# A streaming encoder layer on Trainium2: sample tokens taken into neighbouring stages, and per-tile loads of 128 rows

## The chip, the core and the metric

The kernel runs on one core of a Trainium2 chip. The metric is the device time of one execution in microseconds; the time before is the median of three runs.

## What is computed

One layer of a hybrid encoder, for a prompt of 4096 frames and for 8 running sample streams of 16 frames each (128 sample frames in all). D is 1024. Half of the heads (group A, 8 heads of 64) run a gated delta rule over q, k, v that go through a causal convolution of 4 taps and SiLU; the other half (group B) attend to a band of 576 keys with a bias table. Everything is float32. Cut to what matters here:

```python
def _gated_delta_blocked(q, k, v, g, beta, s0):
    blen = min(CHUNK, t)                        # 64 frames of the prompt, 16 of a sample stream
    gc = jnp.cumsum(g, axis=-1)
    decay = jnp.exp(jnp.where(incl, gc[..., :, None] - gc[..., None, :], -jnp.inf))
    kk = jnp.einsum('bhnid,bhnjd->bhnij', k, k)
    lower = jnp.where(strict, beta[..., :, None] * kk * decay, 0.0) + jnp.eye(blen, dtype=f32)
    rhs = jnp.concatenate([v * beta[..., None], k * (beta * jnp.exp(gc))[..., None]], axis=-1)
    sol = lax.linalg.triangular_solve(lower, rhs, left_side=True, lower=True)
    u, w = sol[..., :dv], sol[..., dv:]
    qk = jnp.einsum('bhnid,bhnjd->bhnij', q, k) * decay
    q_dec, k_tail, g_tot = q * jnp.exp(gc)[..., None], k * jnp.exp(gc[..., -1:] - gc)[..., None], jnp.exp(gc[..., -1])
    def step(s, xs):
        v_new = u_c - jnp.einsum('bhld,bhde->bhle', w_c, s)
        o_c = jnp.einsum('bhld,bhde->bhle', qd_c, s) + jnp.einsum('bhij,bhje->bhie', qk_c, v_new)
        s = s * gt_c[..., None, None] + jnp.einsum('bhld,bhle->bhde', kt_c, v_new)
        return s, o_c

def _layer(...):
    proj = rms_norm(h, ln_g) @ w_in
    qkv_a, a_raw, b_raw, z_a, q_b, k_b, v_b, z_b = jnp.split(proj, split_at, axis=-1)
    xcat = jnp.concatenate([conv0, qkv_a], axis=1)
    conv = jax.nn.silu(sum(xcat[:, j:j + t] * conv_w[j] for j in range(CONV_W)))
    q_a, k_a, v_a = ...                         # q and k normed per head
    beta = jax.nn.sigmoid(b_raw)
    g = -jnp.exp(a_log) * jax.nn.softplus(a_raw + dt_bias)
    o_a, s_new = _gated_delta_blocked(q_a, k_a, v_a, g, beta, s0)
    o_a = rms_norm(o_a, gdn_norm_g).reshape(b, t, W_A) * jax.nn.silu(z_a)
    o_b = band attention over 64-frame chunks and the 8 before, bias by clipped distance
    h = h + jnp.concatenate([o_a, o_b * jax.nn.silu(z_b)], axis=-1) @ w_out
    return h + jax.nn.sigmoid(h @ w_ple_gate) * rms_norm(p_i @ w_ple_proj, ple_norm_g), ...
```

For the sample streams the convolution starts from three stored raw rows each (`state_conv`), the delta rule from stored states S (`state_gdn`, 8 streams x 8 heads x 64 x 64), and the attention bias is read from a table extended by its last entry.

## The kernel before, in words

The kernel is a row of stages, each with its own buffers and semaphores, with a barrier of all engines between two stages (`Phase.end`): project_a, project_b, sample_conv, delta, delta_sample, rel_table, attend, attend_sample, combine. Every engine's instructions stand in the order of the code; SyncE (SP) issues nearly all DMAs.

**project_a** norms x tile by tile (a tile is 128 frames; 32 of the prompt, the 33rd holds the sample frames), splits it into a high and a low part (`xT_hi`, `xT_lo`), and multiplies it by the columns of `w_in` for q, k, v and for the two gates of group A. The loop goes over blocks b of two tiles (256 columns); block 16 has the sample tile alone (128 columns). In a block, each of the 12 groups g of 128 output rows is 8 slices of the contraction times three matmuls (`matmul3`, lines 88 to 90: high x high, high x low, low x high), summed in PSUM `psG`. After the 12 groups come 24 more matmuls with 16 stationary columns for the decay and beta gates (`psAB`). VectorE convolves and turns psAB into decays (`decays(b)`), at the end of a block; ScalarE evacuates and does SiLU. For block 16 nothing is convolved: raw rows go to memory (`rawT_s`). q and k products of a block (`psK`, line 501) and the sums of squares (line 509: 4 matmuls of 32 columns in four column groups, 256 wide) are done during the next block.

**sample_conv** loads those raw rows and the stored rows, convolves them (48 VectorE operations, lines 1358 and 1360), stores the result in `qkvT` and the last rows in the outputs.

**delta** is the sequential delta rule over 32 tiles of two chunks. For each tile `load(t)` issues two loads of `sc` (rows of scales, the same 2 x 512 numbers for 64 partitions, broadcast by a zero stride), two of `UQ` (64 partitions x 4 KB) and one of `za`; `load_raw(x)` brings q, k, v of two tiles at once (`conv_T`). Six tiles of buffers (`BUFS`) are filled ahead. The q/k/v load is 1.5 MB for two tiles. The first VectorE operation of a tile is line 1778.

**delta_sample** does the delta rule of the sample streams at once: transposes and norms, NQ products, an inverse by three doubling levels, then the products of keys and queries with S (line 2027: the state of a stream is stationary, 32 matmuls of 16 columns for the keys and 32 for the queries), transposes of these, the new values, the state update (line 2045, eight matmuls; line 2169, sixteen additions), the outputs.

**rel_table** loads the bias table, extends it and stores it.

## Time before, and how to read its profile

| | us |
| --- | --- |
| median of three runs (lowest to highest) | 3799.37 (3775.93 to 3805.12) |
| the profiled execution, its own time | 3786.45 |
| its span, first to last instruction | 3784.6 |

So 1.9 us lie outside the span. The mean clock granted to TensorE was 0.953. The stages follow each other without overlap, so a stretch of the trace can be cut out for each, and what a stage loses or gains moves the end by as much. The stage boundaries (in us from the span's start) are 784.9, 1735.5, 1770.7, 2136.5, 2246.7 and 2250.7; the three last stages follow.

### The profile page before, as it was taken

The page shows a single profiled execution, that of the slowest core. Times are in us where ns is not written, and L with a number is a line of the kernel's source. Part 1 is how long each engine was busy: PE and PEld are TensorE (multiplying, and loading weights), DVE is VectorE, ACT ScalarE, POOL GpSimd, SP SyncE. Part 2 cuts the span into 40 slices and gives each one's busy share as a digit, 9 for nine tenths or more (in the row PEclk, how much of TensorE's full clock was granted, in tenths as well). Part 3 has the DMA queues.
Part 4 walks back from the last instruction along what each step waited for, and adds up shares of the span by engine and source line. Part 5 has one row for each costly group of instructions (what it writes and reads, how often), then busy time and mean ns, then how long its engine had stood idle before and what let it go on. Part 6 is the DMA issues. An engine that isn't in the chain of part 4 may idle for free. (4 is left out here: it accounts for less than half of the span.)

```text
span 3784.6 us, 68890 instructions
## 1 busy us (share of the span) xinstructions
PE 3476.5 (92%) x26734; PEld 2979.7 (79%) x26734; DVE 2118.8 (56%) x4012; ACT 1362.6 (36%) x2626; POOL 1028.3 (27%) x1315
## 2 busy tenths in 40 slices
PE   7999999969999999994788569999976999999999
PEld 7999999957877788883777557888865888888887
DVE  6777777638978776932334336666654323233232
ACT  5544554433223232111455406666643111111111
POOL 4222222148988444300577600000000000000000
PEclk9999999989999999996798869999988999999999
DMA  5333333345347444335988222222246111121210
GB/s 158 107 104 111 108 112 107 86 133 179 93 128 213 136 138 121 102 99 118 231 244 248 68 65 96 71 85 72 84 152 224 67 60 67 60 72 59 67 67 35
DMA packets 322211, 429.81 MB, mean 114 GB/s; under 512 B 188587, under 2 KB 206283, under 8 KB 317310
## 3 DMA queue, kind: packets, MB, share of 16 engines
q1 hardware_dynamic: 321926, 425.94, 38.0%
q8 instruction: 188, 3.08, 0.3%
q14 instruction: 97, 0.79, 0.1%
HBM read 268.23 MB, written 160.25 MB: 113 GB/s over the span
## 5 line engine op out<-in xcount | busy, mean ns | idle before, releaser
L88 PE MATMUL b_psP<-b_w_hi,b_xT_hi 128*128 128x512 f32 x1320 | 518.8, 393 | 47.1 <-DVE b_xT_lo L1188 30.1
L89 PE MATMUL b_psP<-b_w_lo,b_xT_hi 128*128 128x512 f32 x1320 | 516.6, 391 | 0.0
L90 PE MATMUL b_psP<-b_w_hi,b_xT_lo 128*128 128x512 f32 x1320 | 516.2, 391 | 0.0
L88 PE MATMUL a_psG<-a_xT_hi,a_w_hi 128*128 128x256 f32 (+1 forms) x1632 | 467.8, 287 | 10.3 <-DVE a_xT_lo L559 9.4
L90 PE MATMUL a_psG<-a_xT_hi,a_w_lo 128*128 128x256 f32 (+1 forms) x1632 | 459.6, 282 | 0.0
L89 PE MATMUL a_psG<-a_xT_lo,a_w_hi 128*128 128x256 f32 (+1 forms) x1632 | 459.5, 282 | 0.0
L88 PEld LDWEIGHTS b_psP<-b_w_hi,b_xT_hi 128*128 128x128 f32 x1320 | 249.6, 189 | 105.7 <-DVE b_xT_lo L1188 53.8
L88 PEld LDWEIGHTS a_psG<-a_xT_hi,a_w_hi 128*128 128x128 f32 x1632 | 309.3, 189 | 26.2 <-DVE a_xT_lo L559 9.8
L576 DVE SCALAR_TENSOR_TENSOR a_act<-a_raw,a_taps,a_act 128x256 f32<-128x256 f32 x576 | 308.6, 536 | 20.5
L90 PEld LDWEIGHTS a_psG<-a_xT_hi,a_w_lo 128*128 128x128 f32 x1632 | 309.6, 190 | 0.0
L89 PEld LDWEIGHTS a_psG<-a_xT_lo,a_w_hi 128*128 128x128 f32 x1632 | 309.5, 190 | 0.0
L90 PEld LDWEIGHTS b_psP<-b_w_hi,b_xT_lo 128*128 128x128 f32 x1320 | 249.6, 189 | 52.2
L89 PEld LDWEIGHTS b_psP<-b_w_lo,b_xT_hi 128*128 128x128 f32 x1320 | 249.6, 189 | 51.7
L3009 POOL TENSOR_SCALAR h_var<-h_ssq 128x1 f32<-128x1 f32 x33 | 6.3, 190 | 864.5 <-ACT h_squares L3041 864.5
L2538 DVE CUSTOM_DVE_ANT_0 f_neg<-f_score,f_bias 128x640 f32<-128x640 f32 (+4 forms) x256 | 192.4, 780 | 82.4 <-PE f_score L2438 54.2
L88 PE MATMUL h_psH<-h_w_hi,h_mT_hi 128*128 128x512 f32 x528 | 209.8, 397 | 4.9 <-DVE h_w_lo L107 4.9
L909 DVE TENSOR_TENSOR b_tmp_v<-b_M,b_col_v 128x62 f32<-128x62 f32 (+28 forms) x464 | 205.7, 484 | 3.6
L2357 ACT ACTIVATE f_prob<-f_neg,f_low 128x640 f32<-128x640 f32 (+4 forms) x256 | 201.2, 788 | 17.9 <-DVE f_low L2538 17.9
L90 PE MATMUL h_psH<-h_w_hi,h_mT_lo 128*128 128x512 f32 x528 | 206.9, 392 | 0.0
L89 PE MATMUL h_psH<-h_w_lo,h_mT_hi 128*128 128x512 f32 x528 | 206.7, 392 | 0.0
L90 PE MATMUL h_psG<-h_w_hi,h_hT_lo 128*128 128x512 f32 x528 | 205.5, 389 | 0.0
L89 PE MATMUL h_psG<-h_w_lo,h_hT_hi 128*128 128x512 f32 x528 | 205.4, 389 | 0.0
(376 smaller groups left out, 7398.5 us busy)
## 6 DMA issues: line engine op xcount, KB each, us to landing
rows_b<-b_rows SPq DMA_DIRECT2D x165, 256.0 KB, 2.2
b_x_full<-xT SPq DMA_DIRECT2D x78, 512.0 KB, 4.0
qkvB<-a_act SPq DMA_DIRECT2D x16, 1536.0 KB, 5.1
d_conv_T<-qkvB SPq DMA_DIRECT2D x16, 1536.0 KB, 11.5
xT<-a_x_full SPq DMA_DIRECT2D x33, 512.0 KB, 5.1
h_mixed<-mixed SPq DMA_DIRECT2D x33, 512.0 KB, 4.0
out<-h_y SPq DMA_DIRECT2D x33, 512.0 KB, 2.9
a_x<-in_x_prompt SPq DMA_DIRECT2D x32, 512.0 KB, 4.6
```

The lines of the kernel that those rows point to most:

```text
L88: nc.tensor.matmul(out, x_hi, w_hi, start=first, stop=False)
L89: nc.tensor.matmul(out, x_hi, w_lo, start=False, stop=False)
L90: return nc.tensor.matmul(out, x_lo, w_hi, start=False, stop=last)
L576: v.scalar_tensor_tensor(out, x[:, j:j + N], taps[:, j, g:g + 1], out, ALU.mult, ALU.add).then_inc(conv, 1)
L909: eng.tensor_tensor(t, U[:, c0:c1, j:j + 1].to_broadcast([P, c1 - c0, L]), factor.unsqueeze(1).to_broadcast([P, c1 - c0, L]), ALU.mult).th ...
L2357: e.activation(prob[h % 4][:, 0:n], neg[h % 2][:, 0:n], ACT.Exp, scale=-1.0, bias=low[a.b][:, h:h + 1], accum_out=total[a.b][:, h:h + 1]). ...
L2538: v.tensor_tensor_reduce(neg[h % 2][:, 0:n], score[h % 2][:, 0:n], bias[:, h, KEYS - n:], -1.0 / ROOT, BIG, ALU.add, ALU.min, low[a.b][:, ...
L3009: g.tensor_scalar(var[:, :], ssq[:, :], 1.0 / D, EPS, ALU.mult, ALU.add).then_inc(e_var, 1)
```

## The change

1. **project_a.** Block 16 is gone: the sample tile becomes a third tile of the middle block (b = 8), which is then 384 columns wide. The gate columns leave the split weights; `gate_product(t)` computes them for each tile as 8 plain float32 matmuls of 32 columns and 128 wide, in four column groups of the array, whose four parts VectorE adds up (3 more additions). The decays are spread over the block by a table (`gate_steps`), and Exp and Ln of ScalarE with them. What was done for the last block during block 16 now stands behind the last product.
2. **sample_conv and rel_table are gone.** Their loads, operations and stores are in delta_sample; `qkvT` is no longer stored and loaded.
3. **delta_sample.** The products with S take keys and queries laid out in a zeroed buffer (`padded`) as stationary columns, 64 matmuls of 32 columns x 128, before the levels, and need no transposes back. The state update uses 32 matmuls with 32 rows of contraction and 4 additions; VectorE's decay of S and first output step are moved between the levels.
4. **delta.** The two loads of `sc` now each bring one chunk to all 128 partitions, and one load brings `UQ` for 128 partitions. The source of `sc` is (2 halves, 64 copies, 512 numbers), that of `UQ` (2 halves, 64 rows, 1024 numbers).

```diff
-    WCOLS = QKV + 2 * HA
+    PARTS, PCOLS, ROWS_S = 4, 32, 3
+    MIDDLE = BLOCKS // 2
+    SAMPLE = 2 * MIDDLE + 2
+    order = list(range(SAMPLE)) + [TILES - 1] + list(range(SAMPLE, TILES - 1))
+    sets = list(range(MIDDLE + 1)) + [None] + list(range(MIDDLE + 1, BLOCKS))
     PAIRS = HA // 2
     RING, SLOTS = 6, 7
-    CUTS = [0, 3 * P, 6 * P, 9 * P, WCOLS]
...
-        xT_hi = [ph.sb(f"a_xT_hi{i}", [P, KT, N], F32R) for i in range(2)]
-        xT_lo = [ph.sb(f"a_xT_lo{i}", [P, KT, N], F32R) for i in range(2)]
+        room = [N + P if b == MIDDLE % 2 else N for b in range(2)]
...
         def tiles_of(b):
-            return range(2 * b, min(2 * b + 2, TILES))
+            if b == BLOCKS:
+                return range(0)
+            first = 2 * b + (1 if b > MIDDLE else 0)
+            return range(first, first + (3 if b == MIDDLE else 2))
+
+        gate_steps = {(b, g): [] for b in range(BLOCKS) for g in range(G)}
+        for q, b in enumerate(sets):
+            at, own = (MIDDLE, (9, 10, 11, 12, 13, 14, 15)) if b is None else (b, (0, 1, 2, 3, 4, 5, 6)) if b == MIDDLE else \
+                (b, (4, 5, 6, 7, 8, 9, 10)) if b == MIDDLE + 1 else (b, (5, 6, 7, 8, 9, 10, 11)) if b == 0 else \
+                (b, (0, 1, 3, 4, 6, 7, 8))
+            for kind, g in zip(("sum", "neg", "exp", "plus", "ln", "scan", "beta"), own):
+                gate_steps[at + g // G, g % G].append((kind, q))
+        product_at = {(0, 2): [0, 1], (MIDDLE, 8): [SAMPLE]}
+        for b in range(1, BLOCKS):
+            for x, t in enumerate(t for t in tiles_of(b) if t != SAMPLE):
+                product_at[(b - 1, (9, 11)[x]) if b != MIDDLE + 1 else (b, 1 + x)] = [t]
...
+            def gate_product(t):
+
+                b, a = place(t)
+                q = sets.index(None) if t == SAMPLE else sets.index(b)
...
+                        last = nc.tensor.matmul(psAB[PCOLS * x:PCOLS * (x + 1), at], w_ab[:, k0 + x, :], x_full[t % 2][:, k0 + x, :],
+                                                start=k0 == 0, stop=k0 + PARTS == KT)
+                last.then_inc(ab_ok, 1)
 
             def keys_queries(b, f):
 
...
                         transposes(ahead[1])
-                if b:
-                    pe.wait_ge(rows_ok, b)
-                product(psAB[0:2 * HA, 0:n], slice(QKV, WCOLS), b, n, None).then_inc(ab_ok, 1)
+                    if g == 10 and len(ahead) > 2:
+                        transposes(ahead[2])
+                    for t in product_at.get((b, g), ()):
+                        gate_product(t)
+            for f in range(4):
+                keys_queries(BLOCKS - 1, f)
+            query_sums(BLOCKS - 1)
 
         @block.vector
         def _(v):
...
-            def decays(b, gates):
-                at = V_AB * b
-                n = P * len(tiles_of(b))
-                v.wait_ge(ab_ok, b + 1)
-                v.tensor_scalar(xa[:, 0:n], psAB[0:2 * HA, 0:n], dt_b[:, :], None, ALU.add).then_inc(ab_v, 1)
...
+            def gates(kind, q):
+                at = V_AB * q + PARTS - 1
+                n, sample = (P, True) if sets[q] is None else (N, False)
+                if kind == "sum":
+                    v.wait_ge(ab_ok, ab_done(q))
...
+                    v.tensor_scalar(xa[:, 0:n], psAB[0:2 * HA, 0:n], dt_b[:, :], None, ALU.add).then_inc(ab_v, 1)
+                    for x in range(1, PARTS):
+                        v.wait_ge(ab_v, V_AB * q + x)
+                        v.tensor_tensor(xa[:, 0:n], xa[:, 0:n], psAB[PCOLS * x:PCOLS * x + 2 * HA, 0:n], ALU.add).then_inc(ab_v, 1)
...
 
-def sample_conv(nc, d, s):
...
@@ -1418,7 +1438,7 @@
     W = H * C
     HW = W // 2
     BUFS, ZBUFS = 6, 8
-    LOADS = 4
...
                     sp.wait_ge(t_o, 2 * 2 * (t - BUFS + 1))
                     sp.wait_ge(g_qd, t - BUFS + 1)
                 ok = c_in[b]
-                for e in range(2):
-                    half = slice(e * C, (e + 1) * C)
-                    sp.dma_start(sc[b][half, :, :, :, :],
-                                 d.kqrow[2 * t:2 * t + 2, e * PAIRS:(e + 1) * PAIRS].partition_broadcast(C)).then_inc(ok, 16)
-                    sp.dma_start(UQ[b][half, :, :, :], d.UQ[:, 2 * t + e]).then_inc(ok, 16)
+                for c in range(2):
+                    sp.dma_start(sc[b][:, c, :, :, :].rearrange("p a x i -> p (a x i)"),
+                                 d.kqrow[2 * t + c].rearrange("(e a) x i -> e (a x i)", e=2).unsqueeze(1)
+                                 .to_broadcast([2, C, PAIRS * 2 * C])).then_inc(ok, 16)
+                sp.dma_start(UQ[b][:, :, :, :].rearrange("p h x i -> p (h x i)"),
+                             d.UQ[:, 2 * t:2 * t + 2].rearrange("j e h x i -> e j (h x i)")).then_inc(ok, 16)
                 if t >= ZBUFS:
...
+            pe.wait_ge(states_in, 16 * 2 * PAIRS)
+            for n, (bank, name) in enumerate(((4, "Kz 1"), (7, "Qz 1"))):
+                for_s(pe, name)
+                for p in range(PAIRS):
+                    for e in range(2):
+                        for q in range(QUADS):
+                            last = nc.tensor.matmul(ps[bank][q * RQ:(q + 1) * RQ, p * P:(p + 1) * P],
+                                                    padded[:, n, p * QUADS + q, e, :], S[:, p, 2 * q + e, :],
+                                                    start=p == 0 and e == 0, stop=p == PAIRS - 1 and e == 1)
+                last.then_inc(t_ok, 1)
...
-            for_v(pe, f"vg {NS - 1}")
-            for n in range(HALVES):
-                if n >= 4:
-                    for_v(pe, f"S {n - 4} 1")
-                p, b = n // 2, n % 2 * HS
-                nc.tensor.matmul(ps[(2, 3, 4, 6)[n % 4]][:, :], kn[:, p * P:(p + 1) * P], vgb[:, b:b + HS, p * P:(p + 1) * P],
-                                 start=True, stop=True).then_inc(t_ok, 1)
+            for_v(pe, "vg 1")
+            for h in range(H):
+                for q, bank in enumerate((2, 3, 5, 6)):
+                    rows = slice(q * RQ, (q + 1) * RQ)
+                    last = nc.tensor.matmul(ps[bank][h % 2 * C:(h % 2 + 1) * C, h // 2 * P:(h // 2 + 1) * P],
+                                            kn[rows, h * C:(h + 1) * C], vg2[rows, :, h * C:(h + 1) * C], start=True, stop=True)
+                    if h == H - 1:
+                        last.then_inc(t_ok, 1)
...
+            made = iter(range(GC * 3 * TAPS))
+
+            def convolve(n, first, last):
+                for j in range(first, last):
+                    for g in range(n * GC, (n + 1) * GC):
+                        op = next(made)
+                        out = conv_T[:, g, :].rearrange("p (b t) -> p b t", b=NS)
+                        if j == 0:
+                            v.tensor_scalar(out, xs[:, g, :, 0:TS], taps[:, 0, g:g + 1], None, ALU.mult).then_inc(conv, 1)
+                        else:
+                            v.wait_ge(conv, op - GC + 1)
+                            v.scalar_tensor_tensor(out, xs[:, g, :, j:j + TS], taps[:, j, g:g + 1], out, ALU.mult, ALU.add)\
+                                .then_inc(conv, 1)
...
+            v.tensor_copy(xs[:, :, :, HALO:], raw).then_inc(v_ok, 1)
+            for_v(v, "xs new")
+            convolve(0, 0, TAPS)
+            convolve(1, 0, TAPS)
...
+            level(0)
             for_t(v, "KS")
-            v.tensor_tensor(heads(r1[:, :]), heads(ps[5][:, :]), per_row(bg[:, :]), ALU.mult).then_inc(v_ok, 1)
+            v.tensor_tensor(heads(r1[:, :]), heads(ps[4][:, :]), per_row(bg[:, :]), ALU.mult).then_inc(v_ok, 1)
             for_v(v, "bg KS")
             v.tensor_tensor(r[:, :], vb[:, :], r1[:, :], ALU.subtract).then_inc(v_ok, 1)
+            for_t(v, "QS")
+            v.tensor_tensor(heads(o[:, :]), heads(ps[7][:, :]), per_row(eg[:, :]), ALU.mult).then_inc(v_ok, 1)
+            level(1)
+            v.wait_ge(states_in, 16 * 2 * PAIRS)
+            decay(0)
+            level(2)
+            decay(1)
             for_s(v, "V 1 1")
             v.tensor_tensor(heads(vg[:, :]), heads(vn[:, :]), per_row(et[:, :]), ALU.mult).then_inc(v_ok, 1)
             for_v(v, "vg")
-            for b in range(NS):
-                v.tensor_scalar(vgb[:, b, :], vg[:, :], masks[:, M_OWN, b:b + 1], None, ALU.mult).then_inc(v_ok, 1)
-            v.wait_ge(states_in, 16 * 2 * PAIRS)
             for e in range(2):
-                half = slice(e * C, (e + 1) * C)
-                v.tensor_tensor(sgt[half, :, :].rearrange("k (p b) c -> k p b c", p=PAIRS), S[half, :, :, half],
-                                gt[half, e::2, :].unsqueeze(3).to_broadcast([C, PAIRS, NS, C]), ALU.mult).then_inc(v_ok, 1)
-            for_t(v, "QS")
-            v.tensor_tensor(heads(o[:, :]), heads(ps[7][:, :]), per_row(eg[:, :]), ALU.mult).then_inc(v_ok, 1)
-            for_v(v, "eg QS")
+                v.tensor_scalar(vg2[:, e, :], vg[:, :], masks[:, M_OWN, NS + e:NS + e + 1], None, ALU.mult).then_inc(v_ok, 1)
             for n in range(2):
                 for_t(v, f"O {n}")
                 x = ps[n][:, :].rearrange("p (a m) -> p a m", a=2)
...
@@ -3220,10 +3306,8 @@
     d.rows_b = scratch("rows_b", [T, 5 * s.HB * s.DB])
     project_a(nc, d, s)
     project_b(nc, d, s)
-    sample_conv(nc, d, s)
     delta(nc, d, s)
     delta_sample(nc, d, s)
-    rel_table(nc, d, s)
     attend(nc, d, s)
     attend_sample(nc, d, s)
     combine(nc, d, s)
```

Three places show how instructions move. First SyncE at the start of delta, before: the first two tiles' loads (`d_conv_T` is q, k, v of two tiles).

```order
L1520 DMA d_gt_all<-gt 128x512
L1526 DMA d_conv_T<-qkvB 128x3072
L1536 DMA d_sc<-kqrow 64x2x512
L1538 DMA d_UQ<-UQ 64x1024
L1536 DMA d_sc<-kqrow 64x2x512
L1538 DMA d_UQ<-UQ 64x1024
L1541 DMA d_za<-rows_b 128x512
L1552 DMA d_rows<-ketr 8x64x64
L1553 DMA d_rows<-ssqT 8x4096
```

And now:

```order
L1540 DMA d_gt_all<-gt 128x512
L1546 DMA d_conv_T<-qkvB 128x3072
L1555 DMA d_sc<-kqrow 128x1x512 x2
L1558 DMA d_UQ<-UQ 128x1x1024
L1562 DMA d_za<-rows_b 128x512
L1573 DMA d_rows<-ketr 8x64x64
L1574 DMA d_rows<-ssqT 8x4096
```

Four loads of 64 rows of `sc` and `UQ` in a tile became three of 128 rows.

TensorE at the end of project_a, before: the last gate product, of block 16, and then project_b.

```order
L88 MATMUL a_psAB<-a_xT_hi,a_w_hi 16x128
L89 MATMUL a_psAB<-a_xT_lo,a_w_hi 16x128
L90 MATMUL a_psAB<-a_xT_hi,a_w_lo 16x128
L125 UNCONDITIONAL_BRANCH
L1158 UNCONDITIONAL_BRANCH
L88 MATMUL b_psP<-b_w_hi,b_xT_hi 128x512
```

And now, from the last product of block 15 on:

```order
L88 MATMUL a_psG<-a_xT_hi,a_w_hi 128x256
L89 MATMUL a_psG<-a_xT_lo,a_w_hi 128x256
L90 MATMUL a_psG<-a_xT_hi,a_w_lo 128x256
L595 MATMUL a_psK<-a_act 64x128 x32
L604 MATMUL a_psAB<-a_qsq,a_pair_ones 32x256 x4
L129 UNCONDITIONAL_BRANCH
L1278 UNCONDITIONAL_BRANCH
L88 MATMUL b_psP<-b_w_hi,b_xT_hi 128x512
```

The gate product has left the end, and 36 small matmuls of block 15 that stood within block 16 stand behind the last product.

TensorE in delta_sample, before from the last level to the end (`e_S` are the states, `e_vgb` the new values by stream, `e_r` the right-hand sides):

```order
L1989 MATMUL e_ps<-e_P,e_TT 128x128 x8
L1989 MATMUL e_ps<-e_TT,e_P 128x128 x8
L2027 MATMUL e_ps<-e_KT,e_S 128x16 x32
L2027 MATMUL e_ps<-e_QT,e_S 128x16 x32
L1983 MATMUL e_ps<-e_ident,e_KS 128x128 x4
L1983 MATMUL e_ps<-e_ident,e_QS 128x128 x4
L1989 MATMUL e_ps<-e_r,e_TT 128x128 x8
L1989 MATMUL e_ps<-e_vn,e_NQ 128x128 x8
L2045 MATMUL e_ps<-e_vgb,e_kn 128x512 x8
```

And now, from the transposes of the normed keys to the first level:

```order
L2040 MATMUL e_ps<-e_ident,e_kn 128x128 x4
L2040 MATMUL e_ps<-e_ident,e_kb 128x128 x4
L2040 MATMUL e_ps<-e_ident,e_qn 128x128 x4
L2068 MATMUL e_ps<-e_right,e_KT 128x512 x4
L2075 MATMUL e_ps<-e_S,e_padded 32x128 x64
L2082 MATMUL e_ps<-e_ident,e_TT 128x128 x8
L2046 MATMUL e_ps<-e_T,e_NB 128x128 x8
```

The products with S moved ahead of the levels, and the eight transposes behind them (line 1983) are gone.

## Rows read from the trace of the kernel before

**Rows 1.** The page: share of busy time of each engine; DMA load in 40 slices.

```profile
PE 3476.5 (92%) x26734; PEld 2979.7 (79%) x26734; DVE 2118.8 (56%) x4012; ACT 1362.6 (36%) x2626; POOL 1028.3 (27%) x1315
...
DMA  5333333345347444335988222222246111121210
```

**Rows 2.** Windows by stage: us, busy PE, PEld, DVE, ACT, POOL, clock, DMA share, GB/s.

```profile
0.00:784.90 784.90, 746.90 (x6720) 709.71 (x6720) 552.15 (x1043) 378.56 (x743) 197.08 (x493) 0.99 0.38 109
...
1735.50:1770.70 35.20, 6.74 (x36) 4.46 (x36) 15.35 (x73) 4.34 (x7) 0.50 (x2) 0.55 0.32 56
1770.70:2136.50 365.80, 278.82 (x5408) 254.41 (x5408) 131.10 (x324) 183.34 (x512) 251.52 (x229) 0.83 0.83 211
2136.50:2246.70 110.20, 74.15 (x368) 61.23 (x368) 40.23 (x64) 14.86 (x28) 23.44 (x15) 0.69 0.20 43
2246.70:2250.70 4.00, 0.00 (x0) 0.00 (x0) 0.22 (x1) 0.00 (x0) 0.00 (x0) 0.50 0.02 5
```

**Rows 3.** Timeline of TensorE, end of block 15: start, us, line, operation, shape.

```profile
731.80 0.28 PE L89 MATMUL a_psG<-a_xT_lo,a_w_hi 128*128 128x256 f32 x1
...
732.03 0.28 PE L88 MATMUL a_psAB<-a_xT_hi,a_w_hi 128*16 128x256 f32 x1
...
734.75 0.22 PE L88 MATMUL a_psG<-a_xT_hi,a_w_hi 128*128 128x128 f32 x1
```

**Rows 4.** Timeline of TensorE in project_b.

```profile
1727.99 0.39 PE L88 MATMUL b_psP<-b_w_hi,b_xT_hi 128*128 128x512 f32 x1
1728.22 0.39 PE L89 MATMUL b_psP<-b_w_lo,b_xT_hi 128*128 128x512 f32 x1
```

**Rows 5.** Window of block 16, columns as in rows 2.

```profile
734.60:774.40 39.80, 39.24 (x387) 37.60 (x385) 5.64 (x11) 10.80 (x24) 0.00 (x0) 1.00 0.28 69
```

**Rows 6.** Timeline of TensorE around the sums of squares.

```profile
670.26 0.64 PE L509 MATMUL a_psAB<-a_qsq,a_pair_ones 128*32 128x256 f32 x8
670.83 0.39 PE L88 MATMUL a_psG<-a_xT_hi,a_w_hi 128*128 128x256 f32 x1
```

**Rows 7.** Timeline of VectorE, start of the last decays of project_a.

```profile
774.50 0.34 DVE L582 TENSOR_SCALAR a_xa<-a_psAB,a_dt 16x128 f32<-16x128 f32 x1 [31.71 <-PE a_psAB L90]
```

**Rows 8.** DMA issues: times issued, KB each, median us to landing.

```profile
d_conv_T<-qkvB SPq DMA_DIRECT2D x16, 1536.0 KB, 11.5
...
d_sc<-kqrow SPq DMA_DIRECT2D x64, 256.0 KB, 6.2
d_UQ<-UQ SPq DMA_DIRECT2D x64, 256.0 KB, 7.3
```

**Rows 9.** Windows: steady delta, a 3-row store, loads at attend's start.

```profile
1798.50:2080.00 281.50, 233.66 (x4462) 212.92 (x4464) 107.98 (x267) 152.22 (x427) 202.08 (x182) 0.85 0.94 241
1768.55:1769.55 1.00, 0.00 (x0) 0.00 (x0) 0.00 (x0) 0.00 (x0) 0.00 (x0) 0.50 0.09 18
2260.00:2270.00 10.00, 7.51 (x42) 6.88 (x44) 5.26 (x6) 0.60 (x1) 1.04 (x2) 0.77 0.82 321
```

**Rows 10.** Line 1778, the first VectorE operation of a delta tile.

```profile
L1778 DVE TENSOR_TENSOR d_kt<-d_psA,d_scal x32: 690/691/693, 1798.5 to 2114.3; 128x512 f32<-128x512 f32 x32
```

**Rows 11.** Timeline of VectorE, two delta tiles.

```profile
2097.39 0.69 DVE L1778 TENSOR_TENSOR d_kt<-d_psA,d_scal 128x512 f32<-128x512 f32 x1
...
2105.84 0.69 DVE L1778 TENSOR_TENSOR d_kt<-d_psA,d_scal 128x512 f32<-128x512 f32 x1
```

**Rows 12.** Timeline of VectorE in sample_conv.

```profile
1750.41 2.44 DVE L1358 TENSOR_SCALAR c_acts<-c_xs,c_taps 128x128 f32<-128x128 f32 x12
1752.89 9.79 DVE L1360 SCALAR_TENSOR_TENSOR c_acts<-c_xs,c_taps,c_acts 128x128 f32<-128x128 f32 x36
```

**Rows 13.** Timeline of VectorE in delta_sample.

```profile
2148.93 0.69 DVE L2104 TENSOR_TENSOR e_kn<-e_ps,e_rn 128x512 f32<-128x512 f32 x1 [3.59 <-POOL e_rn L1961]
```

**Rows 14.** Timeline of TensorE in delta_sample.

```profile
2188.71 9.78 PE L2027 MATMUL e_ps<-e_KT,e_S 128*128 128x16 f32 x64
...
2214.59 3.79 PE L1989 MATMUL e_ps<-e_r,e_TT 128*128 128x128 f32 x16 [0.64 <-DVE e_r L2140]
```

More of the change, by code:

```diff
@@ L279, in _ @@
                     spill(1)
-            for b in range(BLOCKS + 1):
+            for b in range(BLOCKS):
                 if b:
@@ L634, in _ @@
                         split_lo(ahead[1])
-                decays(b, gate)
-            decays(BLOCKS, gate_s)
+                    if g == 10 and len(ahead) > 2:
+                        full(ahead[2])
+                    if g == 11 and len(ahead) > 2:
+                        split_lo(ahead[2])
+                    for step in gate_steps[b, g]:
+                        gates(*step)
 GROUPS = 4
@@ new lines, in delta_sample @@
+    RQ = 2 * TS
+    QUADS = P // RQ
+    assert QUADS == 4 and G == 3 * PAIRS and PAIRS * 2 * C == BANK
+    T_STEPS = ["old", "rows out", "rows q", "rows k", "rows v", "K^T", "bK^T", "Q^T"]
+    T_STEPS += [f"products {p}" for p in range(PAIRS)] + ["KS", "QS", "T 0", "T 1"]
+    T_STEPS += [f"{k} {lv} {g}" for lv in range(NL) for k in ("P", "X", "XT") for g in range(2)]
+    T_STEPS += ["V 0", "V 1", "O 0", "O 1"] + [f"dS {q}" for q in range(QUADS)]
+    S_STEPS = [f"{x} {j}" for j in range(3) for x in ("out s", "out p")]
@@ new lines, in delta_sample @@
+    S_STEPS += ["silu q", "squares q", "silu k", "squares k", "silu v", "eg", "gt", "K^T", "et", "bK^T 0", "bK^T 1", "Q^T 0", "Q^T 1"]
+    S_STEPS += ["D"] + [f"{x}z {e}" for x in "KQ" for e in range(2)] + ["T 0", "T 1"]
+    S_STEPS += [f"P {lv} {g}" for lv in range(NL) for g in range(2)]
+    S_STEPS += [f"V {n} {h}" for n in range(2) for h in range(2)] + ["squares o"]
+    V_STEPS = ["xs old", "newest", "xs new", "rel", "ssq q", "ssq k", "td", "dd", "kn", "qn", "kb", "vb", "bg"]
+    V_STEPS += [f"NQ {p}" for p in range(PAIRS)] + ["base", "TT", "level 0"]
@@ L1856, in delta_sample @@
-    G_STEPS += [f"level {lv}" for lv in range(NL)] + ["gate", "var o", "rn o"]
+    V_STEPS += [f"S {q}" for q in range(QUADS)] + ["on", "out"]
+    G_STEPS = ["zeros", "ident", "exponent", "state 0", "right 0", "padded 0", "var q", "var k", "rn", "dd"]
+    G_STEPS += [f"level {lv}" for lv in range(1, NL)] + ["gate", "var o", "rn o"]
+    assert NL == 3
     with ExitStack() as stack:
@@ L1964, in _ @@
                 .then_inc(g_ok, 1)
-            for_v(g, f"NQ {PAIRS - 1}")
-            for lv in range(NL):
+            for_v(g, "level 0")
+            for lv in range(1, NL):
                 masked(g, NB[:, lv, :, :], M_LEVEL + lv).then_inc(g_ok, 1)
@@ L2126, in _, with level @@
                 .then_inc(v_ok, 1)
-            for lv in range(NL):
+            masked(v, NB[:, 0, :, :], M_LEVEL).then_inc(v_ok, 1)
+            def level(lv):
                 for kind, x, banks in (("X", T, (0, 1)), ("XT", TT, (2, 6))):
```

507 lines of the change are left out of this document (256 added, 251 removed).

## The prediction

> **What bounds the kernel now.** I read the page first: TensorE is busy 92% of the span, and the DMA load is far from even, low nearly everywhere and 9, 8, 8 in three slices [rows 1]. Since the stages are cut apart by barriers, I then cut the span at their ends [rows 2]. project_a keeps TensorE busy 746.90 of 784.90 us at a clock of 0.99: every matmul taken out there is time. sample_conv and rel_table are 35.20 and 4.00 us in which hardly any engine works. delta_sample, 110.20 us, has TensorE busy 74.15 us, but at a clock of 0.69, on short dependent steps. delta is the odd one: TensorE 278.82 of 365.80 us, and DMA at a share of 0.83. In its steady part that share is 0.94 at 241 GB/s [rows 9]. So delta runs close to its queue of transfers, and there the change rewrites two thirds of the loads' count. The reader should see two different questions: how much work is saved in four stages (some 100 us at most), and what happens to a queue that is already full.
>
> **project_a.** The step of a 256-column matmul is (732.03 - 731.80) / 2 = 0.115 us; that of a 512-column one 0.23 us [rows 3, 4]. The old gate product of a block starts at 732.03 and the next product at 734.75: 24 matmuls, 2.72 us, in 16 blocks: -43.5 us. Block 16 is 39.80 us [rows 5], all TensorE: -39.8. The middle block gets 384 columns: no row has that width, so it lies between the two steps, 0.115 and 0.23 (nothing, or +33 us); in proportion to the columns it is 0.17, and 12 x 24 = 288 matmuls by 0.055 more are +15.8. The new gate product is 4 plain float32 matmuls in four column groups, 2 rounds, 128 wide; the sums of squares are one round of the same kind 256 wide, and the next product starts 0.57 us after them where an ordinary step would be 0.1 [rows 6]: 0.47 us for the same number of columns, for 33 tiles +15.5. A bound below is nothing, above twice that. The last block's q and k products and sums stood within block 16; now they are behind the last product, with evacuations and stores: the old end took from 774.50 to 784.9, 10.4 us [rows 2, 7], and I put the new one at 20 (ends 10 and 30): +9.5. The decays' additions and the Exp and Ln that now alternate with SiLU cost VectorE and ScalarE, which were busy 552 and 379 of 785 us [rows 2]; TensorE hides them as long as four psG buffers are ahead. For the third tile's split and what slips through I add 5 (0 to 15). Sum **-37.5** (-70 to -5).
>
> **sample_conv and rel_table.** Both stages end: -35.2 and -4.0 [rows 2]. Their work reappears below; the table's copy and stores lie beside other work.
>
> **delta_sample.** In front come the loads of raw rows in place of the convolved ones, and 48 convolution operations, 2.44 + 9.79 us, of which two thirds stand before the sums that make the norms [rows 12]; with copies, SiLU and the transposes I take +15 (10 to 22) before the normed keys, which were there 12.4 us into the stage [rows 13]. The 64 + 64 instructions of the products with S start at 2188.71, and the right-hand side's product starts at 2214.59 [rows 14]: of these 26 us only VectorE's two steps and the last level's own end remain, so -23; the new products move to where TensorE waits for VectorE (ends -15 and -26). From 2214.59 to 2246.7 the end took 32.1 us [rows 2, 14], with eight masks, two decays of S and sixteen additions; two masks and four additions are left: about 22, -10, and some 2 us at the first mask. Sum **-20** (-30 to -5).
>
> **delta.** Per tile the two loads of `sc` and two of `UQ` bring 4 x 256 KB [rows 8] = 1,048,576 bytes, and the rest (half of 1.5 MB of q, k, v, then `za` and the output, 256 KB each) 1,310,720. Two facts of the change decide. The destination has 128 rows in place of 64, and the outermost count of the source is now 2 for all three loads, where it was 64. What does the count do? One stretch shows a transfer with a small outermost count alone: the store of the prompt's last rows, 3 rows of 6 KB. Its stretch shows a share of 0.09 of 16 engines, 1.4 engines, and 18 GB/s, where loads of 128 rows reach 0.82 and 321 GB/s [rows 9]. So a transfer isn't dealt to the engines by its bytes; it is dealt by its outermost steps, and one whose source has two of them can be cut in two only. I take two engines for all three loads. Every one of them would be the same pair, or the loads would take turns; I take the same pair.
>
> The Trainium skill, "DMA: Bandwidth & Descriptors", section "Why a DMA increments its semaphore by 16 and not by 1", says so outright: the number of engines is the largest up to 16 that divides the slowest dimension (other than 1) of both sides, and these are the lowest-numbered ones. By that rule it would be two engines and always the same two, as I take it from the store. Another of its pages, "SBUF — State Buffer", section "Door 1: The DMA port swizzle", speaks for 128 partitions: 64 of them reach only half of the ports. No row here shows that apart, and by it alone the loads would be quicker, which is the rival below.
>
> The price of an engine: 321 / (0.82 x 16) = 24.5 GB/s in the best window, 241 / (0.94 x 16) = 16.0 in delta itself [rows 9]. The latter holds for 16 engines that share memory and ports with each other; two alone are nearer to the former, and I take 24.5. Each of the two moves 524,288 bytes, 21.4 us, and its sixteenth of the rest, 81,920 bytes, 3.3 us: 24.7 us a tile. The compute hides under it: before, tiles came every (2114.3 - 1798.5) / 31 = 10.2 us [rows 10], and 8.45 us where the loads were all in (from 2097.39 to 2105.84) [rows 11]. Six tiles of buffers only shift the start. So 32 x 24.7 = 790, and the last tile needs as long as before behind its load, 2136.5 - 2114.3 = 22 us, with 3 for the start: 815, **+449**. At 16.0 GB/s it is 37.9 us a tile, 1213 + 25, +872. SyncE is no bound: it issues fewer DMAs. `za` and the stores queue behind the pair as well, which the sum holds. attend and after are the same.
>
> **Sum.** 3786.45 - 37.5 - 35.2 - 4.0 - 20 + 449 = 4139 us against the profiled execution's time, which lies within the three runs and 13 us under their median; I leave it at **4140**.
>
> **Rivals.** (a) *The loads are spread after all, and 128 rows are quicker.* If the inner counts (64 copies or rows) are cut as well, all 16 engines work, and a tile needs 2,359,296 / 16 / 24.5 = 6.0 us of DMA, less than the 8.45 of compute. delta then falls by 31 x (10.2 - 8.45) = 54: 3786 - 97 - 54 = **3635**. For it: the queue at 0.94 is what holds delta now, and 64-row loads fill it. Against: the store's 0.09. What decides between it and the forecast is the number k of engines: the pair's work is 1,048,576 / k + 81,920 bytes at 24.5 GB/s. It stays under today's 10.2 us from k = 7 on, and the gain of the other stages (97 / 32 = 3 us a tile) is used up below k = 5. (b) *Spread, and no quicker*: the number of bytes is what counts, delta stays at 366 us: 3786 - 97 = **3690**. (c) *The pair at delta's own rate*, 16.0 GB/s: **4560**; between it and the forecast lies any mixture, for copies of 2 KB rows that are read again and again from one place, or for a rate of the pair that the others slow. The store's own rate, 18 / (0.09 x 16) = 12.5 GB/s, would be beyond it, but is one microsecond with a coarse share.
>
> **How the numbers follow.** Two engines: 0.85, of which 0.68 near 4140 (the other stages' bounds and rates of 23 to 26 GB/s give 4070 to 4220) and 0.17 for slower pairs up to 4560 and beyond. Spread and quicker 0.10 (3635), spread and equal 0.04 (3690), something else 0.01. The range 4070 to 4560 leaves out the 0.15 of spread loads and a little at both ends. Within 1% is about what a measurement of this kernel can't tell from no change. No case lies there but by chance: faster 0.14, same 0.01, slower 0.85.
>
> **What would show it.** In the changed kernel's profile delta is some 815 us long, its DMA share falls to 0.2 to 0.25 (two engines full, fourteen at 3.3 of 24.7 us: (2 + 14 x 0.13) / 16 = 0.24) with 95 GB/s or so, TensorE is busy a third of it with its clock down, and the loads of `sc` and `UQ` land many tiles late: the wait at line 1778's successor ends on a DMA. project_a is 745 to 750 us with no 128-wide block behind block 15, delta_sample 90. The forecast is wrong if delta's DMA share stays over 0.8: then the outermost count doesn't bound the engines. If delta is long but the share is below 0.2, the pair is slower than 24.5 GB/s; if it is above 0.3 the loads take turns on several pairs. An error of project_a or delta_sample is 20 us and can't change the sign.

## The result, and the profile after

| | before | after |
| --- | --- | --- |
| median | 3802.24 us (3775.93 to 3811.56, 4 runs) | 4195.69 us (4191.55 to 4202.45, 4 runs) |
| ratio, 95% interval | | 1.1049 (1.0991 to 1.1106) |
| profiled execution, its span | 3786.45, 3784.6 | 4194.1, 4192.3 |

The kernel became 10.5% slower. The forecast was 4140 within 4070 to 4560, and 4196 was measured. The page of the changed kernel, the same lines as in [rows 1]:

```profile
PE 3462.7 (83%) x26606; PEld 2966.7 (71%) x26606; DVE 2125.2 (51%) x4024; ACT 1390.3 (33%) x2648; POOL 1025.0 (24%) x1313
...
DMA  5343333453565243322332223322224511112121
```

TensorE's busy time hardly moved, its share fell from 92 to 83%. The three slices that stood at 9, 8, 8 are gone, and in their place is a long plateau of 2 and 3: the same bytes in more time. The windows by stage answer to [rows 2] (project_a, project_b, delta, delta_sample; columns as there):

```profile
0.00:773.30 773.30, 720.47 (x6552) 678.78 (x6552) 566.15 (x1094) 404.60 (x762) 194.78 (x493) 0.98 0.39 110
773.30:1731.50 958.20, 913.73 (x3960) 749.34 (x3960) 695.52 (x1258) 265.63 (x342) 530.40 (x496) 0.98 0.45 135
1731.50:2578.30 846.80, 325.58 (x5408) 301.31 (x5408) 133.37 (x324) 183.88 (x512) 250.12 (x229) 0.63 0.28 91
2578.30:2659.90 81.60, 45.10 (x444) 36.32 (x444) 46.81 (x99) 19.08 (x38) 20.87 (x15) 0.73 0.34 63
```

| stage | before | after | change | forecast |
| --- | --- | --- | --- | --- |
| project_a | 784.9 | 773.3 | -11.6 | -37.5 |
| project_b | 950.6 | 958.2 | +7.6 | 0 |
| sample_conv and rel_table | 39.2 | 0 | -39.2 | -39.2 |
| delta | 365.8 | 846.8 | +481.0 | +449 |
| delta_sample | 110.2 | 81.6 | -28.6 | -20 |
| the rest | 1533.9 | 1532.4 | -1.5 | 0 |

The changes sum to +407.7, the difference of the spans, and the misses to 55 us, the profiled 4194 less the 4139 of the sum. In delta, the line that answers to [rows 10], the DMA issues that answer to [rows 8], and three waits of the stretch from 1760 to 2540 (engine and line, what it waited for: us in total, times, longest):

```profile
L1799 DVE TENSOR_TENSOR d_kt<-d_psA,d_scal x32: 690/692/693, 1771.5 to 2555.8; 128x512 f32<-128x512 f32 x32
```
```profile
d_conv_T<-qkvB SPq DMA_DIRECT2D x15, 1536.0 KB, 20.3
d_UQ<-UQ SPq DMA_DIRECT2D x31, 512.0 KB
d_sc<-kqrow SPq DMA_DIRECT2D x61, 256.0 KB
d_za<-rows_b SPq DMA_DIRECT2D x31, 256.0 KB, 21.4
mixed<-d_out SPq DMA_DIRECT2D x27, 256.0 KB, 16.8
```
```profile
POOL d_out L1632 <- DMA mixed<-d_out: 479.1, 25, 65.5
PE d_psC L1726 <- POOL d_Kd L1610: 400.3, 25, 46.6
POOL d_Kd L1610 <- DMA d_UQ<-UQ: 61.5, 3, 24.0
```

TensorE's 400 us of waiting is put down to GpSimd's `Kd`, and GpSimd's to a store; the loads themselves are named for 61.5 us only. One has to follow such a row two steps back before it names the queue.

### The profile page after: what moved, and what is told of

It is laid out like the page before. It is cut to its first block and busy times, and to the rows that moved or that the text cites. A ratio compares the mean times of both kernels' runs of the same rounds, so it can differ in the third digit from the quotient of the medians.

```text
span 4192.3 us, 68687 instructions
## 1 busy us (share of the span) xinstructions
PE 3462.7 (83%) x26606; PEld 2966.7 (71%) x26606; DVE 2125.2 (51%) x4024; ACT 1390.3 (33%) x2648; POOL 1025.0 (24%) x1313
## 5 line engine op out<-in xcount | busy, mean ns | idle before, releaser
L88 PE MATMUL a_psG<-a_xT_hi,a_w_hi 128*128 128x256 f32 (+1 forms) x1536 | 453.3, 295 | 21.1 <-DVE a_xT_lo L663 19.6
L89 PE MATMUL a_psG<-a_xT_lo,a_w_hi 128*128 128x256 f32 (+1 forms) x1536 | 440.8, 287 | 0.0
L90 PE MATMUL a_psG<-a_xT_hi,a_w_lo 128*128 128x256 f32 (+1 forms) x1536 | 440.3, 287 | 0.0
L1726 PE MATMUL d_psC<-d_S,d_Kd 64*64 64x64 f32 x1024 | 62.3, 282 | 401.0 <-POOL d_Kd L1610 400.3
L1726 PEld LDWEIGHTS d_psC<-d_S,d_Kd 64*64 64x64 f32 x1024 | 51.5, 186 | 412.9 <-issue 411.3
L88 PEld LDWEIGHTS a_psG<-a_xT_hi,a_w_hi 128*128 128x128 f32 x1536 | 294.9, 192 | 42.8 <-DVE a_xT_lo L663 23.6
L1810 DVE TENSOR_TENSOR d_r<-d_vt,d_psC 64x256 f32<-64x256 f32 x128 | 51.1, 417 | 495.5 <-PE d_psC L1726 490.2
L680 DVE SCALAR_TENSOR_TENSOR a_act<-a_raw,a_taps,a_act 128x256 f32<-128x256 f32 x576 | 289.0, 502 | 20.6
L90 PEld LDWEIGHTS a_psG<-a_xT_hi,a_w_lo 128*128 128x128 f32 x1536 | 295.0, 192 | 0.0
L1659 ACT ACTIVATE d_vn<-d_psC 64x256 f32<-64x256 f32 x128 | 48.5, 379 | 572.1 <-PE d_psC L1745 572.1
L2444 ACT ACTIVATE f_prob<-f_neg,f_low 128x640 f32<-128x640 f32 (+4 forms) x256 | 201.8, 790 | 17.6 <-DVE f_low L2625 17.6
## 6 DMA issues: line engine op xcount, KB each, us to landing
d_conv_T<-qkvB SPq DMA_DIRECT2D x16, 1536.0 KB, 20.3
```

The source lines that it names most:

```text
L88: nc.tensor.matmul(out, x_hi, w_hi, start=first, stop=False)
L89: nc.tensor.matmul(out, x_hi, w_lo, start=False, stop=False)
L90: return nc.tensor.matmul(out, x_lo, w_hi, start=False, stop=last)
L680: v.scalar_tensor_tensor(out, x[:, j:j + N], taps[:, j, g:g + 1], out, ALU.mult, ALU.add).then_inc(conv, 1)
L1659: e.activation(vn[c, at], psV[x][c, :], ACT.Copy).then_inc(s_vn, 1)
L1726: last = nc.tensor.matmul(psS[x][c, e, p - 2 * x, :], Kd[t % 2][rows_e, p, c], old[rows_e, p, :], start=True, stop=True)
```

## Experiments

All ran on the chip with runs of the kernel before beside them. Totals are medians, ratios are to the kernel before with a 95% interval, the pace of delta is (last - first start of VectorE's first operation of a tile) / 31.

**1. The loads of 64 rows put back.**

```diff
-                for c in range(2):
-                    sp.dma_start(sc ... [2, C, PAIRS * 2 * C]
-                sp.dma_start(UQ ... "j e h x i -> e j (h x i)"
+                for e in range(2):
+                    sp.dma_start(sc[b][half, ...], d.kqrow[2 * t:2 * t + 2, e * PAIRS:(e + 1) * PAIRS].partition_broadcast(C))
+                    sp.dma_start(UQ[b][half, ...], d.UQ[:, 2 * t + e])
```

> The changed kernel with one part undone: the loads of sc and UQ in delta are again four loads of 64 rows, as before the change. Theory (each of the three new loads runs on two DMA engines, because the source's outermost count is 2): delta goes from 846.8 us back to 366, and what is left is the other stages' gain (project_a -11.6, sample_conv -35.2, rel_table -4, delta_sample -28.6 in the profile of the changed kernel, with +7.6 in project_b): 3715 to 3735 us in all. Rival (delta is slower for another reason in the changed kernel, such as its neighbours or buffers): delta stays over 400 us and the total over 3800.

3706.7 us, ratio 0.9742 (0.9717 to 0.9767); delta 366.5 us. The whole loss hangs on these lines, and the rest of the change is worth a gain of 2.6%. The total is 8 us under the lower end that was written down.

**2. Those lines alone, in the kernel before.**

> The kernel before with one part of the change alone: the three loads of 128 rows in delta. Theory (two engines): delta becomes 847 us as in the changed kernel, so 3802 + 481 = 4283 us (4265 to 4300), with a DMA share of 0.28 in delta. Rival (the loss needs the rest of the change as well): clearly less than 4250.

4287.9 us, ratio 1.1277 (1.1257 to 1.1296), within its range: the loads alone make the loss. In the profiled execution delta takes 844.0 us, and 20 us more than before lie in project_a (see the last section). The window of delta:

```profile
1790.00:2634.00 844.00, 324.44 (x5408) 300.12 (x5408) 133.48 (x324) 183.13 (x512) 250.00 (x229) 0.63 0.28 91
```

**3. The same three loads with the source's outer counts exchanged.** The destination, the bytes and the row lengths are the same; rows land at other partitions, so here, and in experiments 4, 5 and 8, delta computes with other values than the reference's.

```diff
-                                 ... .unsqueeze(1).to_broadcast([2, C, PAIRS * 2 * C])
+                                 ... .unsqueeze(0).to_broadcast([C, 2, PAIRS * 2 * C])
-                             d.UQ[:, 2 * t:2 * t + 2].rearrange("j e h x i -> e j (h x i)")
+                             d.UQ[:, 2 * t:2 * t + 2].rearrange("j e h x i -> j e (h x i)")
```

> The changed kernel with the same three loads of 128 rows, same bytes and row lengths, but the source's two outer counts exchanged: 64 outermost, the two halves inside it. The rows land at other partitions (2j + e in place of 64e + j), so the values of delta are those of permuted rows; the work is the same. Theory (the outermost counts decide the number of engines, 64 and 128 give 16): the load of a tile takes 6.0 us of DMA and hides under 8.45 us of compute, delta falls to some 312 us, total near 3670; if 128 rows are no quicker than 64, delta is 366 us and the total 3725. Rival (loads of 128 rows with a broadcast inside, or three big ones in place of four, are slow as such): delta near 847 us, total near 4196.

3664.2 us, ratio 0.9638 (0.9619 to 0.9657). Windows of the steady part of delta, of this run and then of experiment 1:

```profile
1750.00:2020.00 270.00, 235.08 (x5137) 213.72 (x5136) 123.73 (x307) 175.05 (x491) 233.38 (x210) 0.97 0.73 255
```
```profile
1755.00:2072.00 317.00, 263.33 (x5144) 239.88 (x5143) 124.45 (x308) 175.23 (x491) 233.42 (x210) 0.86 0.85 221
```

One exchange of two counts is worth 4195.7 - 3664.2 = 531 us. Against experiment 1 it also shows what three loads of 128 rows are worth once they are spread: the DMA moves 255 GB/s with a share of 0.73 where loads of 64 rows need 0.85 for 221. That is 255 / (0.73 x 16) = 21.8 GB/s an engine against 16.3. delta's pace goes from 10.2 to 8.7 us, close to the 8.45 of [rows 11], and TensorE, busy 235 of 270 us in place of 263 of 317, has a granted clock of 0.97 in place of 0.86.

**4 and 5. Outermost counts of 4 and of 8.** The loads take 4 (8) chunks with 32 (16) copies or rows of each.

```diff
+                at = min(2 * t, 2 * NT - 4)
+                sp.dma_start(UQ[b] ..., d.UQ[0:32, at:at + 4].rearrange("j e h x i -> e j (h x i)"))
```

> The changed kernel with three loads of 128 rows whose source has an outermost count of 4 (four chunks, 32 copies or rows of each): same bytes and row lengths, other rows, so delta's values are of other data. Theory (as many engines as the outermost count): an engine moves 1,048,576 / 4 + 81,920 = 344,064 bytes a tile, at the pair's measured 24.0 GB/s 14.3 us a tile in place of 25.3; delta 31 x 14.3 + 55 to 62 = 500 us, total 3725 + 134 = 3860 (3830 to 3890), DMA share in delta 0.45 to 0.5. Rival (the pair is slow for the 2 KB or 4 KB rows, or memory of one place limits it, whatever the number of engines): pace near 25 us, total near 4190. Rival (anything but 2 is spread fully): near 3725.

> As the run with an outermost count of 4, but 8 (eight chunks, 16 copies or rows of each; delta's values are of other data). Theory (as many engines as the outermost count): an engine of the eight moves 1,048,576 / 8 + 81,920 = 212,992 bytes a tile, at 22 to 24 GB/s 8.9 to 9.7 us, so delta's pace is no longer that of the engines alone; total 3665 to 3700, under the kernel before. Rival (8 is not told from 4, the number of engines is capped lower): 3877.

Count 4: 3877.2 us, ratio 1.0195 (1.0173 to 1.0217). Count 8: 3728.7 us, ratio 0.9787 (0.9758 to 0.9817).

| outermost count | bytes of a full engine per tile | pace, us | GB/s of that engine |
| --- | --- | --- | --- |
| 2 (the change) | 606,208 | 25.3 | 24.0 |
| 4 | 344,064 | 15.4 | 22.4 |
| 8 | 212,992 | 11.2 | 19.1 |
| 64 (experiment 3) | 147,456 | 8.7 | 16.9, not full |

```profile
1755.00:2231.00 476.00, 309.32 (x5137) 286.32 (x5136) 126.39 (x306) 174.86 (x491) 230.42 (x208) 0.71 0.47 148
```
```profile
1755.00:2070.00 315.00, 234.78 (x4603) 215.92 (x4603) 111.36 (x274) 155.88 (x438) 204.82 (x185) 0.83 0.72 219
```

The rows are those of count 4 and of count 8. The time follows the count through all of its values, so the count is the cause. The number of engines can be read where the DMA share is lowest within a tile, with only these loads at work. Such a stretch of the changed kernel, of count 4 and of count 8:

```profile
2022.00:2034.00 12.00, 0.00 (x0) 0.00 (x0) 0.00 (x0) 0.28 (x2) 1.72 (x2) 0.57 0.13 52
```
```profile
2018.00:2026.00 8.00, 7.23 (x125) 6.64 (x122) 3.38 (x8) 4.21 (x11) 0.55 (x1) 0.69 0.26 100
```
```profile
1894.00:1901.00 7.00, 6.33 (x134) 5.75 (x133) 3.54 (x9) 4.96 (x15) 6.84 (x7) 0.96 0.50 176
```

Shares of 0.13, 0.26 and 0.50 are 2, 4 and 8 of 16 engines. It is also the same pair for all three loads: they are issued tiles ahead, and a second pair at work beside the first would show 0.25. In these stretches an engine moves 52 / 2 = 26.0, 100 / 4 = 25.0 and 176 / 8 = 22.0 GB/s.

The rates of the table are lower because they also hold the 81,920 bytes that every engine has of the spread transfers. At experiment 1's 16.3 GB/s these take 5.0 us whatever the count, an estimate from rows. The sums are then 524,288 / 26.0 + 5.0 = 25.2, 262,144 / 25.0 + 5.0 = 15.5 and 131,072 / 22.0 + 5.0 = 11.0 us, and 25.3, 15.4 and 11.2 were measured. The total of count 4 lies where it was expected. That of count 8 is 29 us above its range, whose sum had 22 to 24 GB/s for all of the bytes. Why each of eight is slower than each of two, 22.0 for 26.0, is open; it isn't a ceiling of the core, for with 16 engines 255 GB/s flow.

**6 and 7. One of the two kinds of load alone on the pair.** In 6 `sc` comes by the new loads and `UQ` by 64 rows, in 7 the other way.

> The changed kernel with the new loads of sc alone; UQ comes in two loads of 64 rows as before the change. Theory (bytes on the pair add up): the pair moves 262,144 + (1,310,720 + 524,288) / 16 = 376,832 bytes a tile, at 24.0 GB/s 15.7 us; delta 31 x 15.7 + 55 to 62 = 545 us, total 3707 + 545 - 366 = 3886 (3865 to 3905). Rival (one of the two kinds of load is what is slow): if it is the broadcast of sc, near 4190; if it is UQ, near 3707.

> The changed kernel with the new load of UQ alone; sc comes in two loads of 64 rows as before the change. The run with sc alone on the pair came at 17.6 us a tile, not 15.7. Theory (a byte in a load of 128 rows costs an engine 1/24.4 us per KB, one in the spread loads of 64 rows 1/16.3, as the windows of delta with either give): 262,144 B at 24.4 GB/s are 10.7 us, 114,688 B at 16.3 GB/s 7.0 us, so 17.8 us a tile and a total near 3950, as in the run with sc alone. Rival (it was UQ's 4 KB rows in loads of 64 that made that run late): near 15.7 us a tile, total near 3890.

`sc` alone: 3950.3 us, ratio 1.0392 (1.0344 to 1.0439), pace 17.6. `UQ` alone: 3940.9 us, ratio 1.0348 (1.0319 to 1.0377), pace 17.3. The first missed its 3886 by 64 us and the end of its range by 45: it had priced all bytes of the pair at 24.0 GB/s. By the rates above, 262,144 bytes at 26.0 (10.1 us) and the 114,688 of all spread transfers at 16.3 (7.0 us), the sum is 17.1. The second run was forecast in this way, though at 24.4 for the first part, which no row gives, and came at 17.3 for 17.8. Neither the zero stride of `sc` nor the 4 KB rows of `UQ` is to blame; the bytes on two engines are.

**8. `UQ` with 128 rows, spread, and `sc` with 64.**

> The changed kernel with sc in two loads of 64 rows, and UQ in one of 128 rows with 64 outermost in the source (rows land at partitions 2j + e, so delta's values are those of permuted rows). Theory (128 rows make each byte cheaper for an engine, and only UQ has them here): about half of the gain of both, from 10.2 us a tile to 9.3 to 9.6, total 3675 to 3695. Rival (one of the two gives the whole gain): 3664, or no gain, 3707.

3684.5 us, ratio 0.9686 (0.9657 to 0.9715), as expected; pace 9.25, between 10.2 and 8.7. Half of the bytes give about half of the gain.

**9 to 12. Where project_a's gain went.** All four have the delta loads of 64 rows, so experiment 1 (project_a 774.3 us) is what they stand against.

```diff
-                (b, (0, 1, 3, 4, 6, 7, 8))
+                (b, (0, 1, 3, 4, 6, 7, 10))            # 9: the step beta at group 10, not 8
-        w_hi = ph.sb("a_w_hi", [P, KT, QKV], F32R)
+        w_hi = ph.sb("a_w_hi", [P, KT, QKV + 12], F32R)   # 10: likewise w_lo
-                product_at[(b - 1, (9, 11)[x]) ...] = [t]
+                product_at.setdefault((b - 1, ... 11) ..., []).append(t)   # 11: both tiles at group 11, with 9; 12: 9, 10 and 11
```

> The changed kernel with the delta loads of 64 rows, and in project_a the step beta of the decays (an addition and a reciprocal, 2 us of VectorE) at group 10 of a block in place of group 8, so behind the split of the next block's second tile and not ahead of it. Theory (the 0.5 us that TensorE idles ahead of each block waits for that split, which these 2 us push back): project_a falls from 773 to about 765 us, the waits on a_xT_lo from 19.6 to about 12. Rival (VectorE is late as a whole, by its three additions more a block): no change beyond 1 us.

> The changed kernel with the delta loads of 64 rows, and in project_a 12 unused columns at the end of each slice of the split weights, so that slices are 6192 bytes apart and not 6144 (before the change 6208). Theory (the step of a 256-column matmul rose from 0.1182 to 0.1197 us with the slices' distance in memory): the mean step goes back to 0.118 and project_a loses some 6 us. Rival (the step has to do with something else in the stage): 0.1197 stays.

> As the run with beta later, and the gate products of both tiles of a block stand together at group 11 in place of groups 9 and 11 (but for the middle block). Theory (of the 0.77 us that a gate product costs, over half is the change between the two kinds of matmul, paid once in place of twice): project_a another 5 us shorter (4 to 8), near 760 us; total near 3694. Rival (the cost is the eight matmuls' own): no gain beyond 1 us.

> The run with gate products in pairs, with 12 unused columns in each slice of the split weights as well; all values as in the reference. Theory (the two gains lie on TensorE's own path and add up): project_a some 6 us shorter than 765.6, total 3685 to 3695. Rival (the gain of the stride is eaten by a wait that comes next, as in the run with the stride alone, where the total stayed): no gain beyond 2 us in project_a.

| | total, us | ratio (95%) | project_a, us |
| --- | --- | --- | --- |
| 1: loads only | 3706.7 | 0.9742 (0.9717 to 0.9767) | 774.3 |
| 9: beta later | 3706.1 | 0.9756 (0.9721 to 0.9791) | 769.6 |
| 10: stride | 3705.5 | 0.9745 (0.970 to 0.979) | 773.0 |
| 11: 9 with gates paired | 3697.8 | 0.9735 (0.9701 to 0.977) | 765.6 |
| 12: 11 with stride | 3695.6 | 0.971 (0.9682 to 0.9738) | 760.7 |

The intervals of the ratios overlap, so the totals hardly tell these apart; the stage's length in one profile each does, if profiles of the same code differ there by about 1 us (773.3 in the changed kernel, 774.3 in experiment 1). Waits of TensorE in project_a, of the changed kernel and of experiment 9:

```profile
PE a_psG L88 <- DVE a_xT_lo L663: 19.6, 13, 9.4
```
```profile
PE a_psG L88 <- DVE a_xT_lo L663: 14.3, 2, 9.4
```

Thirteen waits became two, 5.3 us less, and the stage is 4.7 us shorter where some 8 were expected. Of the two that are left, 9.4 us are at the start and stood in the kernel before too, and 4.9 us stand ahead of the middle block, which needs a third tile split. The stride is as its theory has it: slices 6192 bytes apart bring the step of a 256-column matmul from 2.88 / 24 = 0.120 back to 2.84 / 24 = 0.118, here as the starts of two groups 24 matmuls apart, of the changed kernel and of experiment 10.

```profile
272.00 0.28 PE L88 MATMUL a_psG<-a_xT_hi,a_w_hi 128*128 128x256 f32 x1
...
274.88 0.28 PE L88 MATMUL a_psG<-a_xT_hi,a_w_hi 128*128 128x256 f32 x1
```
```profile
270.93 0.28 PE L88 MATMUL a_psG<-a_xT_hi,a_w_hi 128*128 128x256 f32 x1
...
273.77 0.28 PE L88 MATMUL a_psG<-a_xT_hi,a_w_hi 128*128 128x256 f32 x1
```

That would be 7 us in the stage, and 6 were expected. Alone it gave 1.3, no more than profiles differ: TensorE was busy 5.5 us less (714.6 for 720.1) and waited for the split 22.8 us in place of 19.5. Behind experiment 11 it gave 4.9. Pairing the gate products gave 4.0, at the lower end of the 4 to 8 expected. Version 12 computes all that the reference does and has the lowest median of those that do, 0.971 of the kernel before; 11 isn't told from it by its total.

## Why the prediction was right, and where its sum was off

**Delta: mechanism right, sized 32 us short.** The step that a transfer is dealt by its outermost steps, so two engines for all three loads and the same pair, held: counts of 2, 4, 8 and 64 give paces in that order, and the share is 0.13 where these loads work alone. The Trainium skill's rule ("DMA: Bandwidth & Descriptors", "Why a DMA increments its semaphore by 16 and not by 1") gives 2, 4 and 8 engines for these counts, and here the trace agrees: 0.13, 0.26 and 0.50 of 16; which engines they are no view shows. The row that the step was taken from was thin, one microsecond of a store of 3 rows at 1.4 engines [rows 9]; it fitted few engines and fixed no number, which only the runs did. The price of 24.5 GB/s from attend's window was right to 2% on the whole (24.0), and in part by luck: the loads' bytes went at 26.0, so 20.2 us and not 21.4, and the spread ones at about 16.3, so 5.0 us and not 3.3. The 32 us are 0.6 us x 31 for the pace (25.3 for 24.7) = 19, and 12 for the start: the first tile begins 40.0 us into the stage (1731.5 to 1771.5), where the sum had 24.7 + 3 = 27.7. Why the start took longer is open. Of the signs written down, TensorE's low clock (0.63) came; the DMA share of the stage was 0.28, above the 0.2 to 0.25, as the spread bytes kept the other fourteen engines busy longer than priced; and the waits ended on GpSimd and a store more than on a load.

**The rival of spread loads** was wrong for this kernel, and its arithmetic right where its condition holds: experiment 3 spreads them, and delta falls to 318 us (forecast 312). Its total of 3635 was 29 us too low, most of it project_a's missing gain of 26. Rival (b), 3690, is refuted too, for spread loads of 128 rows are quicker. The Trainium skill's page "SBUF — State Buffer" ("Door 1: The DMA port swizzle") lets partitions 0 to 63 reach half of the ports only. The measured 16.3 against 21.8 GB/s an engine agrees in sign, but the number of loads changed along with their rows, so no run shows the ports themselves.

**The point of decision** was put just below k = 5 engines for the whole kernel. Count 4 gives 1.02 and count 8 0.98 of the kernel before, so it lies between them, as worked out. That delta's pace would be under 10.2 us from k = 7 on was wrong: count 8 gives 11.2, since the spread bytes went at about 16.3 GB/s and those of the eight engines at 22.0, where 24.5 had been put down for both.

**project_a: +26 against the sum.** The steps that failed were three of its terms (the new gate product, the waits for the split, the tail) and one that was missing. Around a gate product the changed kernel reads

```profile
285.01 0.28 PE L90 MATMUL a_psG<-a_xT_hi,a_w_lo 128*128 128x256 f32 x1
285.22 0.65 PE L580 MATMUL a_psAB<-a_x_full,a_w_ab 128*32 128x128 f32 x16
285.80 0.39 PE L88 MATMUL a_psG<-a_xT_hi,a_w_hi 128*128 128x256 f32 x1
```

From the last product to the next are 0.79 us where a step is 0.12, and the first step behind it is 0.22 (the next product starts at 286.02): 0.77 more than without, not 0.47, since the change of kind was counted on one side only; 33 x 0.3 = +10. Pairing two of them gives 0.3 us a block back (43.3 became 43.0): in experiment 11 the two together cost 1.20 us (the last product starts at 286.74, the second one behind them at 288.18, less two steps) in place of 2 x 0.77. So the change of kind and back is 0.34 of the 0.77, not over half as was expected there. The waits for the split are 19.6 us in place of 9.4 (line 559 before), 4.5 of it ahead of the middle block and 5.7 in eleven other waits: +5 beyond the 5 put down, and here the prediction's "TensorE hides them" failed: VectorE was busy 566 of 773 us, far from full, but its 2 us for beta stood ahead of the one operation that was due. The missing term is the step, 0.0015 us x 288 x 15 = +6.5, from the weights' new stride. The tail was 23.6 us for 20 (from 749.7 to 773.3).

These are 10 + 5 + 6.5 + 3.6 = 25 of the 26. The two big terms hold: block 16 and the old gate products are gone. The wide block took 60.2 us for 43.9, +16.3 where 15.8 was worked out, in which a gate product more and a slower clock (0.97 over the block) are contained. The net of a normal block is that 2.72 us were taken out and 44.1 us became 43.9.

**delta_sample: -28.6 for -20**, by its end. The normed keys came at 28.4 us for 12.4 (+16, forecast +15), as these rows show together with the new end:

```profile
2606.67 0.69 DVE L2212 TENSOR_TENSOR e_kn<-e_ps,e_rn 128x512 f32<-128x512 f32 x1 [0.31 <-POOL e_rn L2019]
```
```profile
2619.01 3.70 PE L2075 MATMUL e_ps<-e_S,e_padded 128*32 128x128 f32 x128
...
2643.07 2.05 PE L2046 MATMUL e_ps<-e_r,e_TT 128*128 128x128 f32 x16 [2.03 <-DVE e_TT L2242]
```

From keys to the right-hand side's product there are 36.4 us for 65.7, -29 against the -25 (with the mask) of the sum: the products with S take 3.7 us where they took 23.4 (2188.71 to 2212.1). From there to the end are 16.8 us for 32.1, -15 where -10 was put down, with the two decays of S moved between the levels; no run parts these terms.

**project_b** was forecast at 0 and shows +7.6; its code is the same, and in the eleven other profiles with the new project_a it takes 949 to 954 us, in experiment 2, with the old one, 950.2. So the new project_a isn't its cause, and the spread of the other profiles, 5 us, doesn't cover it; why this one took 958 is open.

## What to carry to other kernels

Look at the outermost count of both sides of a load before its bytes or its rows: a pair of halves outermost leaves it to two engines here, however large the transfer, and the other transfers then land late. A broadcast does no harm as such: the old loads of `sc` had 64 copies outermost, the new ones two halves. In a profile this is a falling DMA share with longer landings of unrelated transfers, while the engines' waits name each other. Work taken off the busiest engine is a gain only if what stood beside it is still in time; follow the one operation that the next block waits for, not the busy share of its engine.
